# Block 1's recurrence: rows spread by transfers, a halved Fourier table, and the gate columns in the rotary key's tile

## The chip, the cores and the metric

The kernel is one program on one core of a Trainium2 chip. The metric is the device time of a whole execution, in microseconds; less is better.

## The reference

The network has a first part of two layers (width 1024, 512 positions), and a second part of two layers that the change doesn't touch. A layer of the first part is a gated feed-forward, a mixer, a second feed-forward and a gated embedding. The mixer is this:

```python
u = rmsnorm(h, mix_norm[i]) @ w_in[i]
c_q, c_kv, k_rope, m_x, m_v, m_o, m_if, f_in = split_cols(u, IN_SPLITS)
y_mla = mla_mixer(c_q, c_kv, k_rope, cos, sin, ...)           # 4 heads, latent attention
y_mlstm = mlstm_mixer(m_x, m_v, m_o, m_if, ...)               # 4 heads of 64, both directions
y_fnet = fnet_mixer(f_in, fnet_w[i], fnet_b[i])
y = jnp.concatenate([y_mla, y_mlstm, y_fnet], axis=-1)
h = h + y @ w_out[i]
```

`IN_SPLITS` is 384, 256, 64 (the rotary key), 256, 256, 256, 16 (the gates `m_if`: input and forget gate, two directions, four heads) and 256 (`f_in`). The mLSTM's chunked scan has a closed form over all 512 positions: a weight exp(D - m) on each pair of positions, with the running maximum m, and a denominator that is held above exp(-m):

```python
m_t = jnp.maximum(m_inter, jnp.max(D, axis=-1))
w_intra = jnp.exp(D - m_t[..., None])
s = jnp.einsum('bhtd,bhsd->bhts', qc, kc) * w_intra
h = numer / jnp.maximum(jnp.abs(denom), jnp.exp(-m_t))[..., None]
```

The Fourier mixer takes the real part of a two-dimensional transform, over the 512 positions and the 64 channels of a group, and a linear map per group:

```python
y = jnp.fft.fftn(zg, axes=(1, 3), norm='ortho').real.astype(z.dtype)
return jnp.einsum('bsgc,gce->bsge', y, w).reshape(B, S, FNET_WIDTH) + b
```

## The kernel before, in words

Activations lie transposed: features over the 128 partitions, the 512 positions along the free dimension. Float32 data are multiplied in one of two ways. In the large projections weights and activations are split into a high and a low part, and each product of 128x128 by 128x512 is three matmuls. Elsewhere plain float32 goes to TensorE, and one product shows as two records in the profile.

The weights of the large projections come through a ring (`weight_items`): 512 KB a tile, three raw buffers, four split ones. SyncE loads them in a fixed order, ScalarE makes the high part, VectorE the low part.

A layer's mixer has three stages around the change. A stage ends for all engines together.

**Projection** (`Project1`, at the end of the first stage and of the long stage between the layers). Eleven tiles of 128 output columns, each 24 matmuls over the whole input, then four tiles that give `m_v` and `f_in` with positions on the partitions ("the rows"). The tiles are cq (3), ckv (2), m_x (2), m_o (2), the rotary key twice (64 + 64 columns, so that it lies on both halves of the partitions), and the gates, at rows 0, 32, 64 and 96 of a tile of their own. VectorE scales each tile out of PSUM (`copied`; the last one `spread`). ScalarE then adds the gate biases (L1537, L1538) and scales half of the rows (L1470). SyncE loads `uq` and `ukv` for the next stage after the last ring tile.

**Attention** (`mixer1_attention`). It also makes the mLSTM's convolution, q and k, and its gate rows: the running sums and maxima are computed on 36 partitions and end in `rows_a`, `rows_m` (which holds -m) and `rows_t` (exp of -m-like thresholds), one row for each head and direction.

**Recurrence** (`mixer1_mlstm`). Eight groups (head pair p, direction d, head of the pair e), four steps each, 32 steps. Step j of a group handles 128 key positions against the queries that see them: 512, 384, 256 or 128 columns. For a step VectorE makes the argument (L2015: the row m, spread over all partitions, plus a column, at most 0), ScalarE takes the exponential (L1968), VectorE multiplies by the scores (L2024), GpSimd masks the diagonal square (L2052), and TensorE sums with the values (L1937). Four buffers `wgt` join them; VectorE works on the argument of step s and then the product of step s-1. Two groups make a pair q: ScalarE evacuates their sums (`evacuate`, L1948, L1949), VectorE bounds the denominator (`bound`, L1994, L1996), inverts it in four pieces between the steps (L2000), and GpSimd multiplies and adds (L2059, L2061, L2063). TensorE's own instruction order is written out by hand in the loop over the steps, with these placed between the sums:
- 16 score products of 64 rows (L1875), each copied to SBUF by ScalarE (L1880);
- 8 spreads (L1887): a product with a column of ones-in-one-row puts row m of a group on all 128 partitions of ps2 or ps3, where L2015 reads it;
- 4 threshold products (L1920) that spread two rows of `rows_t` over the halves of ps7, copied to SBUF by ScalarE (L1978);
- the Fourier mixer in ps4 (L1854, L1856, L1858): positions against a cosine and a sine table of 512 columns each (16 products), channels (4), the linear map (2), each result copied by ScalarE (L1865, L1867). A copy stands in ScalarE's order in the fourth step of each group.

After the last sums TensorE makes eight products that nobody reads (`idle_products`, L358), while VectorE finishes the last pair (L2035 to L2043).

Of the kernel before, what the change touches and what calls it, by code (L numbers as in the profile page):

```python
# [42 lines left out]
def constant_columns():  # L43
# [36 lines left out]
    out["dft_c"], out["dft_s"] = dc, ds  # L80
# [26 lines left out]
BLOCK1 = ("rot_mla", "from", "dft_c", "dft_s")  # L107
# [50 lines left out]
def program(nc, t, where, ctx):  # L158
# [295 lines left out]
    def weight_items():  # L454
# [1025 lines left out]
    class Project1(Project):  # L1480
# [3 lines left out]
        def __init__(self, st, l, m, x, source, space):  # L1484
            super().__init__(st, x, source, 11, S)
# [12 lines left out]
        def sp(self, sp):  # L1498
# [5 lines left out]
            sp.dma_start(ukv.rearrange("p k m -> p (k m)"), t["ukv"][self.l, :, :]).then_inc(self.next_landed, 16)  # L1504
            sp.wait_ge(self.next_landed, 32)

        def pe_after(self, pe, j):
# [6 lines left out]
            if j == 10:  # L1514
# [3 lines left out]
        def act(self, act):  # L1518
            y, cq, ckv, kr, mx, mo, gi, gf, vz, uq, ukv = self.m
            for j in range(self.count + 4):  # L1520
# [11 lines left out]
                if j == 8:  # L1532
# [3 lines left out]
            for rows_, bias, r in ((gi, "i_bias", 0), (gf, "f_bias", 64)):  # L1536
                A.activation(rows_[0:32, :], kr_tmp[r:r + 32, :], ACT.Identity, bias=col(self.l, c1, bias)[0:32, :])  # L1537
                A.activation(rows_[32:36, :], kr_tmp[r + 32:r + 36, ::-1], ACT.Identity, bias=col(self.l, c1, bias)[32:36, :])  # L1538
            self.act_rows(act, self.parts)

        def dve(self, dve):
            y, cq, ckv, kr, mx, mo, gi, gf, vz, uq, ukv = self.m
            dst = [cq[:, 0, :], cq[:, 1, :], cq[:, 2, :], ckv[:, 0, :], ckv[:, 1, :], mx[:, 0, 2:2 + S], mx[:, 1, 2:2 + S],
                   mo[:, 0, :], mo[:, 1, :], kr, kr_tmp]
            for j in range(self.count):
                if j == 0:
                    ring.low(dve, self.n0 + HL)
                    V.memset(mx[:, :, 0:2], 0.0)
                    V.memset(mx[:, :, S + 2:S + 4], 0.0)
                    for i in range(2):  # L1550
# [3 lines left out]
                V.tensor_tensor(dst[j], ps[j % 4][:, :], R[:, :], ALU.mult).then_inc(self.spread if j == 10 else self.copied, 1)  # L1554
# [8 lines left out]
                if j == 9:  # L1563
                    self.nq.invert(dve)
                    self.nq.dve_finish(dve)
                if j == 10:
# [7 lines left out]
    def mixer1_buffers():  # L1574
# [10 lines left out]
        part, spec, second = a.get(2, 2, S), a.get(2, S), a.get(2, S)  # L1585
        dft, fw = b.get(2, ST, S), b.get(2, P)
        return (yv, cq, ckv, kr, mx, mo, gi, gf, vz, uq, ukv), (part, spec, second, dft, fw)
# [5 lines left out]
    kr_tmp = arena[:, SPARE_AT:SPARE_AT + S]  # L1593

# [17 lines left out]
    def mixer1_attention(l, m, work):  # L1612
# [17 lines left out]
        with Stage() as st:  # L1630
# [9 lines left out]
                                                        st.sem("cols_done"))  # L1640

            @st.block.sync
            def _(sp):
                sp.dma_start(ws.rearrange("p a b m -> p (a b m)"), t["mqk"][l, :, :]).then_inc(landed, 16)

# [153 lines left out]
    def mixer1_mlstm(l, m, work, spectrum):  # L1799
# [4 lines left out]
        part, spec, second, dft, fw = spectrum  # L1804
# [5 lines left out]
        thr, larger = conv, absf  # L1810
# [8 lines left out]
        last_banks = (6, 6, 1, 0)  # L1819

# [8 lines left out]
        with Stage() as st:  # L1829
# [3 lines left out]
            m_spread, arg_ready, exp_ready = st.sem("m_spread"), st.sem("arg_ready"), st.sem("exp_ready")  # L1833
            weighted, wgt_ready = st.sem("weighted"), st.sem("wgt_ready")
            used, t_spread, thr_ready, dir_ready = st.sem("used"), st.sem("t_spread"), st.sem("thr_ready"), st.sem("dir_ready")
# [3 lines left out]
            def _(sp):  # L1839
                sp.dma_start(dft.rearrange("p a j s -> p (a j s)"), t["dft"]).then_inc(dft_landed, 16)  # L1840
                sp.dma_start(fw.rearrange("p a m -> p (a m)"), t["fnw"][l, :, :]).then_inc(dft_landed, 16)

            def fourier(pe, j, k):

                bank = ps[4][:, :]
                if k == 0:
                    if j:
                        pe.wait_ge(dft_copied, j)
                    else:
                        pe.wait_ge(dft_landed, 32)  # L1850
                c = j // 2 if j < 4 else j % 2
                last = ST - 1 if j < 4 else 1 if j < 6 else 0
                if j < 4:
                    mm = T.matmul(bank, vz[:, k, 384 + c * P:384 + (c + 1) * P], dft[:, j % 2, k, :], start=(k == 0), stop=(k == last))  # L1854
                elif j < 6:
                    mm = T.matmul(bank, C("dft_s") if k else C("dft_c"), part[:, c, k, :], start=(k == 0), stop=(k == last))  # L1856
                else:
                    mm = T.matmul(bank, fw[:, c, :], spec[:, c, :], start=True, stop=True)  # L1858
                if k == last:
                    mm.then_inc(dft_done, 1)  # L1860

            def fourier_copy(act, j):
                act.wait_ge(dft_done, j + 1)
                if j < 6:
                    ins = A.activation(part[:, j // 2, j % 2, :] if j < 4 else spec[:, j - 4, :], ps[4][:, :], ACT.Copy)  # L1865
                else:
                    ins = A.activation(y[:, j, :], ps[4][:, :], ACT.Identity, bias=col(l, c1, "fnet_b", j - 6))  # L1867
# [14 lines left out]
            def spread(pe, g):  # L1882

                p, d, e = groups[g]
                if g >= 2:
                    pe.wait_ge(arg_ready, ST * (g - 1))
                T.matmul(ps[2 + g % 2][:, :], pick(36, 32 * d + 2 * p + e), rows_m[0:36, :], start=True, stop=True) \  # L1887
                 .then_inc(m_spread, 1)

            @st.block.tensor  # L1890
            def _(pe):
                for g in range(2):
                    spread(pe, g)
                for m in range(4):
                    scores(pe, m)
                for s_, (g, j) in enumerate(steps):
# [5 lines left out]
                    if k == 0:  # L1902
                        fourier(pe, g, 0)
                    elif k == 1:
                        if g < 6:
                            fourier(pe, g, 1)
                        if 1 <= g < 7:
                            spread(pe, g + 1)
                    elif k == 2:
                        if g < 4:  # L1910
                            fourier(pe, g, 2)
                            fourier(pe, g, 3)
                    else:
                        if g < 4:
                            scores(pe, 8 + 2 * g)
                            scores(pe, 9 + 2 * g)
                        if e == 0:
                            if q:
                                pe.wait_ge(thr_ready, q)
                            T.matmul(ps[7][:, :], pick_pair(36, 5 * d + p), rows_t[0:36, :], start=True, stop=True).then_inc(t_spread, 1)  # L1920
# [40 lines left out]
            def _(act):  # L1961
                for m in range(4):
                    scores_copy(act, m)
                for s_, (g, j) in enumerate(steps):
# [9 lines left out]
                    if k == 0 and e == 1:  # L1974
                        act.wait_ge(t_spread, q + 1)
                        if q >= 2:
                            act.wait_ge(dir_ready, q - 1)
                        A.activation(thr[:, q % 2, :], ps[7][:, :], ACT.Copy).then_inc(thr_ready, 1)  # L1978
# [4 lines left out]
                    if k == 3:  # L1983
                        fourier_copy(act, g)
# [5 lines left out]
            def bound(dve, order, q):  # L1990

                dve.wait_ge(evacuated, 2 * q + 2)
                dve.wait_ge(thr_ready, q + 1)
                order.done(V.scalar_tensor_tensor(out=larger, in0=dens[q % 2], scalar=-1.0, in1=thr[:, q % 2, :],  # L1994
# [8 lines left out]
            def _(dve):  # L2003
                order = Order(dve, st.sem("dve_order"))
                for s_ in range(len(steps) + 1):
                    if s_ < len(steps):
# [3 lines left out]
                        if s_ % ST == 0:  # L2010
# [1377 lines left out]
```

## Time and profile before

| | |
|---|---|
| median of three runs | 3802.32 us (3802.03 to 3806.3) |
| profiled execution | 3797.43 us, its span 3795.7 us |
| mean granted clock of TensorE | 0.972 of full speed |
| busy: TensorE / VectorE / ScalarE / GpSimd | 3683.5 / 2212.1 / 1297.3 / 744.9 us |
| projection, layer 0 | 391.4 to 468.1 us of the span |
| attention, layer 0 | 468.1 to 561.95 us |
| recurrence, layer 0 | 561.95 to 644.2 us |
| recurrence, layer 1 | 1661.35 to 1742.1 us |

Times inside the execution are microseconds from the start of its span. "PE" is TensorE's matmuls and "PEld" its weight loads, "DVE" is VectorE, "ACT" ScalarE, "POOL" GpSimd, "SPq" SyncE's queue of transfers. The granted clock is a share of full speed, 2.4 GHz.

### The profile page before, as it was taken

To read this page: it belongs to the slowest core of one execution; us is meant where nothing else is said; L and a number is where in the kernel's file an instruction comes from. 1 tells how busy PE (TensorE), PEld (TensorE's weight loads), DVE (VectorE), ACT (ScalarE), POOL (GpSimd) and SP (SyncE) were. 2 spreads that over 40 slices of the span, in tenths; PEclk is the share of its full clock that TensorE was granted. 3 is DMA by queue.
4 is the path that set the end of the run, shared out by engine and by line. 5 is a ranking of instruction groups with operands and counts; after the bars stand their busy time and mean duration, and the time that the engine had idled before them with its cause. 6 is when DMAs were issued, how large, how long until landed. Compare 5 with 4: busy or idle time off the path is not lost. (4 is left out here: it accounts for less than half of the span.)

```text
span 3795.7 us, 41460 instructions
## 1 busy us (share of the span) xinstructions
PE 3683.5 (97%) x16570; PEld 2860.5 (75%) x16570; DVE 2212.1 (58%) x2936; ACT 1297.3 (34%) x1876; POOL 744.9 (20%) x448
## 2 busy tenths in 40 slices
PE   8999999999999999999999999999999999999999
PEld 6888744888878888546888876786888767867887
DVE  7655557655575555457755576565544556645444
ACT  3223235422242223334422344444222343543221
POOL 3432002244204330001434013120000020300000
PEclk9999999999999999999999999898999998989999
DMA  5443200444334443102444322002333220012332
GB/s 175 144 137 116 94 24 23 135 137 131 125 100 134 136 134 102 60 24 89 140 132 138 102 79 61 6 1 67 95 95 100 83 79 21 1 51 85 99 100 83
DMA packets 93087, 345.40 MB, mean 91 GB/s; under 512 B 10977, under 2 KB 11233, under 8 KB 92001
## 3 DMA queue, kind: packets, MB, share of 16 engines
q1 hardware_dynamic: 92896, 342.76, 28.2%
q8 instruction: 132, 2.16, 0.2%
q14 instruction: 59, 0.48, 0.0%
HBM read 340.62 MB, written 2.10 MB: 90 GB/s over the span
## 5 line engine op out<-in xcount | busy, mean ns | idle before, releaser
L412 ACT ACTIVATE w_hi<-raw 128x1024 fp32r<-128x1024 f32 (+2 forms) x540 | 558.5, 1037 | 1814.1 <-PE ps L336 1733.1
L334 PE MATMUL ps<-xs_hi,w_hi 128*128 128x512 f32 x2312 | 911.3, 394 | 2.5 <-DVE arena L1300 2.5
L336 PE MATMUL ps<-xs_hi,w_lo 128*128 128x512 f32 x2312 | 903.6, 391 | 0.0
L335 PE MATMUL ps<-xs_lo,w_hi 128*128 128x512 f32 x2312 | 903.4, 391 | 0.0
L422 DVE TENSOR_TENSOR w_lo<-raw,w_hi 128x1024 fp32r<-128x1024 f32 (+2 forms) x540 | 676.0, 1253 | 148.0 <-ACT w_hi L412 147.4
L334 PEld LDWEIGHTS ps<-xs_hi,w_hi 128*128 128x128 f32 x2312 | 436.3, 189 | 105.0 <-issue 14.9
L335 PEld LDWEIGHTS ps<-xs_lo,w_hi 128*128 128x128 f32 x2312 | 436.2, 189 | 93.8 <-issue 3.6
L336 PEld LDWEIGHTS ps<-xs_hi,w_lo 128*128 128x128 f32 x2312 | 436.2, 189 | 91.5
L334 PE MATMUL ps<-hd_hi,w_hi 128*128 128x512 f32 x1288 | 503.3, 391 | 1.5 <-DVE hd_lo L1037 1.5
L336 PE MATMUL ps<-hd_hi,w_lo 128*128 128x512 f32 x1288 | 501.2, 389 | 0.0
L335 PE MATMUL ps<-hd_lo,w_hi 128*128 128x512 f32 x1288 | 501.1, 389 | 0.0
L827 POOL TENSOR_SCALAR arena<-arena,parg 128x768 f32<-128x768 f32 x128 | 305.4, 2397 | 955.7 <-DMA arena<-in_ada 697.6
L1033 DVE TENSOR_TENSOR arena<-arena,ps 128x512 f32<-128x512 f32 x132 | 90.7, 687 | 355.4 <-PE ps L336 350.7
L334 PEld LDWEIGHTS ps<-hd_hi,w_hi 128*128 128x128 f32 x1288 | 241.7, 188 | 53.1 <-DVE hd_lo L1037 2.0
L335 PEld LDWEIGHTS ps<-hd_lo,w_hi 128*128 128x128 f32 x1288 | 241.8, 188 | 51.0 <-issue 1.0
L336 PEld LDWEIGHTS ps<-hd_hi,w_lo 128*128 128x128 f32 x1288 | 241.7, 188 | 50.2
L835 POOL TENSOR_TENSOR arena<-arena 128x768 f32<-128x768 f32 x112 | 224.5, 2004 | 9.6 <-POOL arena L833 0.6
L1028 DVE TENSOR_TENSOR arena<-ps,stream_rstd 128x512 f32<-128x512 f32 x132 | 91.2, 691 | 230.9 <-PE ps L336 230.5
L1059 DVE SCALAR_TENSOR_TENSOR arena<-ps,stream_rstd 128x512 f32<-128x512 f32 x96 | 66.4, 691 | 156.9 <-PE ps L336 156.1
L2190 POOL TENSOR_SCALAR arena<-arena,par 128x512 f32<-128x512 f32 x4 | 10.3, 2582 | 671.7 <-DVE arena L2392 671.3
L1062 DVE TENSOR_TENSOR stream<-stream,arena 128x512 f32<-128x512 f32 x144 | 112.3, 780 | 4.9
L334 PE MATMUL ps<-ys_hi,w_hi 128*128 128x512 f32 x256 | 101.4, 396 | 2.7 <-DVE w_lo L422 2.7
(480 smaller groups left out, 4624.0 us busy)
## 6 DMA issues: line engine op xcount, KB each, us to landing
raw<-in_ffn_gu SPq DMA_DIRECT2D x264, 512.0 KB, 3.8
arena<-in_ada SPq DMA_DIRECT2D x64, 768.0 KB, 5.7
raw<-in_ffn_dn SPq DMA_DIRECT2D x96, 448.0 KB, 3.3
raw<-in_in_t SPq DMA_DIRECT2D x60, 512.0 KB, 3.7
raw<-in_ffn_dn SPq DMA_DIRECT2D x48, 512.0 KB, 3.5
raw<-in_out SPq DMA_DIRECT2D x32, 512.0 KB, 3.8
raw<-in_pleg SPq DMA_DIRECT2D x16, 512.0 KB, 3.7
raw<-in_in_r SPq DMA_DIRECT2D x8, 512.0 KB, 3.9
```

Of the source, the lines that this page charges most:

```text
L334: T.matmul(bank, lhs_hi(k), rhs_hi(k), start=(first and k == 0), stop=False)
L335: T.matmul(bank, lhs_hi(k), rhs_lo(k), start=False, stop=False)
L336: mm = T.matmul(bank, lhs_lo(k), rhs_hi(k), start=False, stop=(last and k == kt - 1))
L412: A.activation(self.hi[:, n % HL, 0:size], raw[:, n % RAW, 0:size], ACT.Copy).then_inc(self.high_done, 1)
L422: V.tensor_tensor(self.lo[:, n % HL, 0:size], raw[:, n % RAW, 0:size], self.hi[:, n % HL, 0:size].bitcast(F32), ALU.subtract).then_inc(sel ...
L827: G.tensor_scalar(aw[:, e, :], aw[:, e, :], cond(k0 + e), None, ALU.mult).then_inc(self.scaled, 1)
L835: ins = G.tensor_tensor(a, a, aw[:, e, :], ALU.add)
L1028: V.tensor_tensor(gn[:, j % 2, :], ps[2 * (j % 2)][:, :], R[:, :], ALU.mult).then_inc(self.gate_read, 1)
L1033: V.tensor_tensor(hf[:, j % 2, :], gn[:, j % 2, :], ps[2 * (j % 2) + 1][:, :], ALU.mult).then_inc(self.up_read, 1)
L1059: V.scalar_tensor_tensor(out=tmp[:, o % 2, :], in0=ps[4 + o % 2][:, :], scalar=self.scales[o], in1=R[:, :], op0=ALU.mult, op1=ALU.mult).th ...
L1062: V.tensor_tensor(h[:, o, :], h[:, o, :], tmp[:, o % 2, :], ALU.add).then_inc(self.h_updated, 1)
L2190: G.tensor_scalar(cv[:, c, :], cx[:, c, 0:S], w_(0), None, ALU.mult).then_inc(self.tap, 1)
```

## The change

- The gates' 16 columns move into the second half of the rotary key's tile; the tile of gates goes, so the projection has ten tiles. The product gives the rotary key once; ScalarE copies it to both halves of the partitions. Four transfers of SyncE move four gate rows each to the partitions where they lay before (`gate_rows`), whose first 32 are set to zero by VectorE at the start of the projection.
- Eight transfers in the attention stage spread the eight rows of `rows_m` over 128 partitions of SBUF, five into tiles free by then and three, behind `copied` 14, into a new tile; the spreads of TensorE go, and L2015 reads SBUF.
- Eight transfers at the start of the recurrence spread `rows_t` over halves of `thr`; the threshold products and ScalarE's copies of them go. `bound` waits for all eight.
- The position transform uses one table of 512 columns: cosines of 257 frequencies and sines of 255 (8 products of 512 columns). The channel transform makes the lower 257 and the mirrored 255 positions from that, in eight products of 257 or 255 columns; ScalarE writes the mirrored part in reverse order. Banks ps4 and ps7 take turns.
- The 18 Fourier products stand at every 7/4th step, and ScalarE's copies one step behind the last product of each.

```diff
@@ weight_items
-            columns(t["in1_g"][l, :, :], 1)
@@ Project1
-            super().__init__(st, x, source, 11, S)
+            super().__init__(st, x, source, 10, S)
@@ Project1.sp
+            sp.wait_ge(self.spread, 1)
+            for g in range(2):
+                for d in range(2):
+                    r = HD + 2 * H * g + H * d
+                    sp.dma_start(gate_rows[g][32 * d:32 * d + H, :], kr_tmp[r:r + H, :]).then_inc(self.gates_moved, 16)
             sp.wait_ge(self.next_landed, 32)
@@ Project1.act
             act.wait_ge(self.spread, 1)
-            for rows_, bias, r in ((gi, "i_bias", 0), (gf, "f_bias", 64)):
-                A.activation(rows_[0:32, :], kr_tmp[r:r + 32, :], ...)
-                A.activation(rows_[32:36, :], kr_tmp[r + 32:r + 36, ::-1], ...)
+            for half in (slice(0, HD), slice(HD, P)):
+                A.activation(kr[half, :], kr_tmp[0:HD, :], ACT.Copy)
+            act.wait_ge(self.gates_moved, 64)
+            for rows_, bias, r in ((gi, "i_bias", gate_rows[0]), (gf, "f_bias", gate_rows[1])):
+                A.activation(rows_[0:32, :], r[0:32, :], ...)
+                A.activation(rows_[32:36, :], r[32:36, ::-1], ...)
@@ Project1.dve, at j == 0 ahead of the norm
+                    for rows_ in gate_rows:
+                        V.memset(rows_[0:32, :], 0.0)
@@ mixer1_attention, SyncE
+                sp.wait_ge(rows_ready, 3)
+                for g, dst in enumerate((soft, lf, F, a, M)):
+                    r = mlstm_row(g)
+                    sp.dma_start(dst, rows_m[r:r + 1, :].unsqueeze(1).to_broadcast([1, P, S])).then_inc(m_spread, 16)
+                sp.wait_ge(copied, 14)
+                for g in range(5, 8):
+                    r = mlstm_row(g)
+                    sp.dma_start(m_rows[:, g - 5, :], ...).then_inc(m_spread, 16)
+                sp.wait_ge(m_spread, 128)
@@ mixer1_mlstm, SyncE, behind dft and fw
+                for q in range(4):
+                    for e in range(2):
+                        r = mlstm_row(2 * q + e)
+                        sp.dma_start(thr[HD * e:HD * e + HD, q, :], ...).then_inc(t_spread, 16)
@@ mixer1_mlstm, TensorE
-                for g in range(2):
-                    spread(pe, g)
-                    if k == 0:
-                        fourier(pe, g, 0)
...
-                        if 1 <= g < 7:
-                            spread(pe, g + 1)
...
-                            T.matmul(ps[7][:, :], pick_pair(36, 5 * d + p), rows_t[0:36, :], ...).then_inc(t_spread, 1)
+                    if s_ in FOURIER_AT:
+                        fourier(pe, FOURIER_AT.index(s_))
+                if j < 2:
+                    mm = T.matmul(bank[:, :], vz[:, k, 384 + c * P:384 + (c + 1) * P], dft[:, k, :], ...)
+                elif j < 4:
+                    src = part[:, c, MID + 1:S] if k % 2 else part[:, c, 1:MID] if k else part[:, c, 0:MID + 1]
+                    dst = bank[:, MID + 1:S] if k >= 2 else bank[:, 1:MID] if k else bank[:, 0:MID + 1]
+                    lhs = C("dft_c") if k % 2 == 0 else C("dft_n") if k == 3 else C("dft_s")
+                    mm = T.matmul(dst, lhs, src, ...)
@@ mixer1_mlstm, ScalarE
-                        A.activation(thr[:, q % 2, :], ps[7][:, :], ACT.Copy).then_inc(thr_ready, 1)
...
-                    if k == 3:
-                        fourier_copy(act, g)
+                    if s_ in COPIED_AT:
+                        fourier_copy(act, COPIED_AT.index(s_))
+                    A.activation(spec[:, c, 0:MID + 1], bank[:, 0:MID + 1], ACT.Copy)
+                    ins = A.activation(spec[:, c, MID + 1:S], bank[:, S - 1:MID:-1], ACT.Copy)
@@ mixer1_mlstm, VectorE
-                        V.tensor_scalar(wgt[:, s_ % 4, r], ps[2 + g % 2][:, r], acol[:, j, rc:rc + 1], 0.0, ALU.add, ALU.min)
+                        V.tensor_scalar(wgt[:, s_ % 4, r], m_of[g][:, r], acol[:, j, rc:rc + 1], 0.0, ALU.add, ALU.min)
```

`FOURIER_AT` is `[7 * f // 4 for f in range(18)]`, `COPIED_AT` the steps behind its items 3, 7, 11, 15, 16 and 17, `MID` is 256. In the norm's waits of the projection (j == 7, 8, 9) the numbers fall by one where they counted from the end.

## Rows read from the trace of the kernel before

**Rows 1.** Windows, one a stage: length, busy us of each engine, clock, DMA share.

```profile
core 0: us, PE busy (x) PEld busy (x) DVE busy (x) ACT busy (x) POOL busy (x), PEclk, DMA share, GB/s
391.40:468.10 76.70, 74.32 (x326) 60.16 (x325) 38.12 (x42) 21.27 (x29) 0.00 (x0) 1.00 0.32 105
468.10:561.95 93.85, 88.43 (x246) 41.28 (x247) 53.45 (x113) 33.67 (x64) 2.26 (x4) 0.96 0.01 3
561.95:644.20 82.25, 77.59 (x192) 32.05 (x192) 53.35 (x97) 38.48 (x80) 19.93 (x36) 0.88 0.08 28
1661.35:1742.10 80.75, 74.98 (x192) 31.82 (x192) 53.21 (x97) 38.47 (x80) 19.93 (x36) 0.92 0.08 28
```

**Rows 2.** Timeline of the recurrence, VectorE and GpSimd: start, us, instruction, [idle before].

```profile
592.44 0.69 DVE L1994 SCALAR_TENSOR_TENSOR arena<-arena 128x512 f32<-128x512 f32 x1 [1.15 <-ACT arena L1949]
...
609.49 0.69 DVE L1994 SCALAR_TENSOR_TENSOR arena<-arena 128x512 f32<-128x512 f32 x1 [1.15 <-ACT arena L1949]
...
620.32 1.82 DVE L2024 TENSOR_TENSOR arena<-arena 128x512 f32<-128x512 f32 x1
...
623.60 0.90 DVE L1994 SCALAR_TENSOR_TENSOR arena<-arena 128x512 f32<-128x512 f32 x1
...
632.29 0.56 DVE L2024 TENSOR_TENSOR arena<-arena 128x384 f32<-128x384 f32 x1 [1.46 <-ACT arena L1968]
...
620.31 1.27 POOL L2061 TENSOR_TENSOR arena<-arena 128x512 f32<-128x512 f32 x1
```

**Rows 3.** Windows of the recurrence in layer 0, in four stretches.

```profile
561.95:589.90 27.95, 27.06 (x64) 10.69 (x65) 9.48 (x19) 11.88 (x25) 3.66 (x8) 0.82 0.22 80
589.90:607.00 17.10, 17.10 (x49) 6.99 (x48) 11.90 (x23) 9.35 (x20) 4.52 (x9) 1.00 0.00 0
607.00:623.60 16.60, 13.53 (x34) 4.71 (x32) 14.36 (x26) 10.51 (x21) 6.82 (x11) 1.00 0.00 1
623.60:644.20 20.60, 19.91 (x50) 9.66 (x50) 17.60 (x33) 6.74 (x16) 4.93 (x9) 0.75 0.00 0
```

**Rows 4.** Timeline of TensorE around the end of step 7.

```profile
589.59 0.49 PE L1937 MATMUL ps<-arena 128*128 128x128 f32 x2
589.92 1.02 PE L1854 MATMUL ps<-arena 128*128 128x512 f32 x2
590.78 1.02 PE L1937 MATMUL ps<-arena 128*128 128x512 f32 x2
```

**Rows 5.** Timeline of TensorE in the projection, the first and the 25th of 25 matmuls.

```profile
399.46 0.39 PE L334 MATMUL ps<-xs_hi,w_hi 128*128 128x512 f32 x1
...
404.90 0.39 PE L334 MATMUL ps<-xs_hi,w_hi 128*128 128x512 f32 x1
```

**Rows 6.** Timelines of VectorE and of the weight loads, start of the projection; a memset.

```profile
393.64 3.35 DVE L615 RECIPROCAL stream_rstd<-arena 128x512 f32<-128x512 f32 x1 [0.20 <-ACT arena L610]
...
397.78 0.97 PEld L1433 LDWEIGHTS ps<-consts,stream_squares 128*128 128x128 f32 x8 [0.73 <-DVE arena L1554]
...
480.68 0.48 DVE L1761 MEMSET arena<- 36x512 f32 x1 [0.17 <-DVE arena L1760]
```

**Rows 7.** Timelines of ScalarE and SyncE, end of the projection.

```profile
447.25 0.73 ACT L1537 ACTIVATE arena<-arena,par 32x512 f32<-32x512 f32 x1 [1.83 <-DVE arena L1554]
...
466.12 1.57 ACT L1470 ACTIVATE arena<-ps,rowsum 128x256 f32<-128x256 f32 x4 [15.93 <-PE ps L336]
...
449.22 0.43 SPq L1504 DMA_DIRECT2D arena<-in_ukv  x1
```

**Rows 8.** The page's transfers: KB of one, median us from issue to landing.

```profile
arena<-in_dft SPq DMA_DIRECT2D x2, 2048.0 KB, 7.4
...
arena<-in_ukv SPq DMA_DIRECT2D x2, 1024.0 KB, 8.8
...
arena<-in_mqk SPq DMA_DIRECT2D x2, 256.0 KB, 3.3
```

**Rows 9.** Groups by form: busy us and mean ns of one, then idle before.

```profile
L2015 DVE TENSOR_SCALAR arena<-ps,arena 128x512 f32<-128x512 f32 x8 | 5.8, 726 | 11.7 <-PE ps L1887 11.7
...
L1796 DVE TENSOR_SCALAR arena<-arena 128x512 f32<-128x512 f32 x16 | 7.8, 486 | 0.6
```

More of the change, by code:

```diff
@@ L104, in constant_columns @@
     return out
[L107 removed]
+BLOCK1 = ("rot_mla", "from", "dft_c", "dft_s", "dft_n")
 BLOCK2 = ("rot_win", "strict4", "levels", "window", "restart")
@@ L1553, in dve @@
                 dve.wait_ge(ring.used, self.n0 + j + 1)
-                V.tensor_tensor(dst[j], ps[j % 4][:, :], R[:, :], ALU.mult).then_inc(self.spread if j == 10 else self.copied, 1)
+                V.tensor_tensor(dst[j], ps[j % 4][:, :], R[:, :], ALU.mult).then_inc(self.spread if j == 9 else self.copied, 1)
                 if j:
@@ L1593, in program @@
     kr_tmp = arena[:, SPARE_AT:SPARE_AT + S]
+    gate_rows = [arena[:, SPARE_AT + (1 + g) * S:SPARE_AT + (2 + g) * S] for g in range(2)]
     def rotate(dve, order, x, turned, table, tmp):
@@ L1809, in mixer1_mlstm @@
         wgt = sp_.get(4, S)
-        thr, larger = conv, absf
+        larger = absf
+        m_of = [soft, lf, F, a, M] + [m_rows[:, i, :] for i in range(3)]
         dens, nums = [sp_.get(S), second[:, 0, :]], [sp_.get(S), second[:, 1, :]]
@@ L1819, in mixer1_mlstm @@
         last_banks = (6, 6, 1, 0)
+        FOURIER_AT = [7 * f // 4 for f in range(18)]
+        COPIED_AT = [FOURIER_AT[f] + 1 for f in (3, 7, 11, 15, 16, 17)]
+        MID = S // 2
         def head(a_, p, e, cols):
@@ L1901, in _ @@
                         scores(pe, 5 + 2 * s_)
[L1902 to L1920 removed]
+                    if s_ in FOURIER_AT:
+                        fourier(pe, FOURIER_AT.index(s_))
+                    if k == 3 and g < 4:
+                        scores(pe, 8 + 2 * g)
+                        scores(pe, 9 + 2 * g)
                     if k == 0:
@@ L2033, in _ @@
                     dve.wait_ge(evacuated, 2 * q + 2 + i)
-                    dve.wait_ge(thr_ready, q + 1)
-                    order.done(V.scalar_tensor_tensor(out=most, in0=den, scalar=-1.0, in1=thr[:, q % 2, cols],
+                    order.done(V.scalar_tensor_tensor(out=most, in0=den, scalar=-1.0, in1=thr[:, q, cols],
                                                       op0=ALU.mult, op1=ALU.max))
@@ L3092, in _ @@
             proj.dve(dve)
-    mixer1_attention(0, m1, work)
+    mixer1_attention(0, m1, work, spectrum[-1])
     parts = mixer1_mlstm(0, m1, work, spectrum)
@@ L3149, in _ @@
             proj.dve(dve)
-    mixer1_attention(1, m1, work)
+    mixer1_attention(1, m1, work, spectrum[-1])
     parts = mixer1_mlstm(1, m1, work, spectrum)
@@ L3315, in lay_out @@
     cq, ckv, kr, mx, mv, mo, mif, fin = [w[:, :, o[i]:o[i + 1]] for i in range(8)]
-    f["in1_t"] = tile_pairs(np.concatenate([cq, ckv, mx, mo, kr, kr], 2))
-    gates = np.zeros((L, D, P), np.float32)
-    for g in range(2):
-        for d in range(2):
-            r = 64 * g + 32 * d
-            gates[:, :, r:r + H] = mif[:, :, 8 * g + 4 * d:8 * g + 4 * d + 4]
-    f["in1_g"] = rows(gates)
+    rest = np.zeros((L, D, 48), np.float32)
+    f["in1_t"] = tile_pairs(np.concatenate([cq, ckv, mx, mo, kr, mif, rest], 2))
     f["in1_r"] = rows(np.concatenate([mv, fin], 2))
```

101 lines of the change are left out of this document (51 added, 50 removed).

## The prediction

> **What bounds the kernel now.** I read the table of windows first, one stretch for each stage that the change touches in layer 0, and the last of them again in layer 1 [rows 1]. The reader should compare TensorE's busy time with the length: 74.32 of 76.70 us in the projection, 77.59 of 82.25 in the recurrence (74.98 of 80.75 in layer 1), where VectorE has 53.35 and ScalarE 38.48. The clock granted to TensorE is a mean of 0.88 and 0.92 there. Then the timeline of the recurrence, which I cut where VectorE starts `bound` (L1994) [rows 2]: 30.5 us from 561.95 to 592.44 (A), 17.05 to 609.49 (B), 14.1 to 623.60 (C), 20.6 to the stage's last sum at 644.2 (D). In B TensorE has no gap, 17.10 of 17.10 us; in C, 13.53 of 16.60, it is no longer the bound, and VectorE with 14.36 nearly is [rows 3]. So work taken from TensorE is worth its full price in A and B and little in C and D, where VectorE has to be looked at instead.
>
> **The projection.** One weight tile of 24 products goes; 24 products lie between the two rows of the tile's timeline [rows 5]: 5.44 us. The phase has no gap, so -5.44 a layer. At its start two memsets of 32x512 are put ahead of VectorE's reciprocal. One of 36x512 takes 0.48 us, so they take 0.96; the reciprocal waited 0.20 for ScalarE anyway, and the other 0.76 go straight on, because the row-sum products, which need tile 0 copied, waited 0.73 already [rows 6]. +0.76 a layer (nothing, if they hid wholly behind ScalarE's square root).
> At its end the gates now lie in the rotary key's tile. ScalarE, released at 447.25 less 5.44 = 441.8, makes two copies of 64x512 (1.2 us by a 128x512 copy's 0.6), waits for four small transfers, and does its four gate rows (2.9 us). Behind it wait only its scaled row copies, which can't start before TensorE ends, at 466.12 less 5.44 = 460.7 [rows 7]. SyncE issues the four behind `uq` and `ukv`, at about 444.3. Queued behind these they land some 9 us later, by the 8.8 of `ukv` [rows 8], at 453, and ScalarE is ready at 456: covered by 4.7 us. Costed at nothing; if they landed another 9 us later, 4.3 a layer.
> Projection: -4.7 a layer, -9.4 in all.
>
> **The attention stage.** It gains eight broadcasts of 256 KB on SyncE's queue, 2 MB like the Fourier table, which landed in 7.4 us [rows 8]. The stage lasts 94 us and moves 3 GB/s [rows 1]; only the stage's end waits for them. Nothing, and still nothing if they were eight times dearer. 64 KB more of constants at the start: under 0.2 us, left out.
>
> **The recurrence.** A full 512-column product here is two records, 0.86 us from one start to the next [rows 4]. Gone are 8 spreads of m and 4 threshold products; of 22 Fourier products 18 are left, 8 of them half as wide, worth 14. 20 x 0.86 = 17.2 us a layer. ScalarE loses four threshold copies, which matters in D alone. Where TensorE's products go:
> A: before, 12 scores, 3 spreads, 1 threshold, 8 Fourier and sums worth 5: 29 x 0.86 = 24.9, measured 28.1 to the end of step 7 at 590.08 [rows 4]. After, 12 + 5 + 5 = 22: 18.9. The first Fourier product still waits for the table. With half the bytes, between `mqk`'s 3.3 us for 256 KB and the table's 7.4 for 2 MB [rows 8], it and `fnw` land about 6 us in, when six scores are just through: 1.2 us idle. Half clock cost up to 4 us here (the mean is 0.82 [rows 3]), less in layer 1; I put 1.5. Step 7 ends at 21.6. The evacuation up to `bound` keeps its 2.4 (590.08 to 592.44): 24.0 against 30.5, -6.5. With no half clock -8, with as much as before -4.
> B: TensorE needs 4 scores, 3 full and 2 half Fourier products and 5 of sums: 13 x 0.86 = 11.2 instead of 17.05. VectorE becomes the bound: it is busy 11.90 in this stretch [rows 3]. The argument instruction (L2015) read m from PSUM, 0.73 us at 512 columns; a tensor_scalar of this size from SBUF takes 0.49 [rows 9]. The four widths of a group make 2.5 times that 0.24, 1.2 a pair of groups, of which I take 1.0, as part of it overlaps the next instruction: 10.9 left. Waits that remain: 1.15 for the evacuation [rows 2], 0.4 for exponentials. And a new friction: VectorE's product at 620.32 took 1.82 us beside GpSimd's 1.27 us instruction [rows 2], against 0.69 usually. Each step's mask runs just when the next argument starts, and that now has an SBUF source. In half of the eight steps a reciprocal lies between; for the other four I take 0.2 each, 0.8 (bounds: nothing, and a whole mask of 0.46). B = 13.2, -3.85.
> The Trainium skill (SBUF — State Buffer, the section on the doors of SBUF) says that VectorE and GpSimd share a port pair as "an exclusive lock, not a bandwidth split", which VectorE needs in two-port modes and with two SBUF inputs. The slowed product agrees. By the rule each of the four meetings costs the rest of a mask, and B would be 14.2.
> C: VectorE-bound already: -1.0 (arguments), -0.7 (it waited for a spread), +0.8 (masks), +0.3 (evacuation): -0.6.
> D: -1.46 (at 632.29 VectorE waited for an exponential [rows 2], which stood behind the threshold copy, which stood behind TensorE), -0.7 (the last Fourier copy no longer stands ahead of the last evacuation), -0.5 (arguments), +0.4 (masks): -2.3.
> Layer 0: -13.2. Layer 1's stage is 1.5 shorter to start with, for a better clock: -11.7. Together -24.9, with the projection -34.3. The profiled execution took 3797.4 (its span 3795.7), so 3763; the median of the runs shown, 3802.3, is 4.9 above it, and against that the forecast is 3768.
>
> **The clock.** The stretch after the stage's start and the one behind TensorE's gap in C were granted 0.82 and 0.75 [rows 3]: for part of each, 1.2 of 2.4 GHz. After the change TensorE has 6 us of work in C and as much in D, against 13 of VectorE's, so it will pause all through, and I expect half clock in most of both. It then needs 12 against 13 and is just hidden. The eight idle products at the end take 6.9 us at full and 13.8 at half clock against VectorE's tail of 9: up to 4 us a layer.
>
> **Rivals.**
> 1. Half clock in A and B too. TensorE needs 30 us there, and each us at half clock costs 0.5. For it: layer 0's A. Against it: both are dense, and B stands at 1.00. With 15 us more of it a layer, and 2 for the idle products, +9.5 a layer: 3787.
> 2. The other side, slower: the clock stays at 1.2 GHz through the recurrence. TensorE's 43 us there become 86, with 3 at the start and 9.6 of tail 98 against 82.25 and 80.75: +34 and -9.4, 3826. It decides from a stage of 87 us on, which is all of A and B at half clock.
> The Trainium skill (TensorE: Matmul & The Clock Gate, the section on oscillation) tells of kernels in which TensorE falls back again and again as it idles between bursts; the trace agrees for one gap.
> 3. VectorE is the true bound and TensorE's work fills its waits: only the projection is left, 3793. Against it: VectorE waited 5 us in B, mostly for what stood behind TensorE.
> 4. No locks, evacuation hidden, no half clock in A: 22.5, 12, 12.3, 17, some 5.5 a layer less: 3757.
> 5. Gate transfers late, 4.3 a layer: 3777.
>
> **Chances.** The forecast (3760 to 3779) 0.55, rival 1 0.13, 2 0.03, 3 0.06, 4 0.18, 5 0.05. The range, 3750 to 3788, leaves out 2 and 3 and reaches over 4 and 1. A measurement of this kernel can tell about 0.2%, 7.6 us: faster 0.93, within 0.04, slower 0.03.
>
> **What would show it.** Ten projection tiles, the reciprocal with no wait before it; ScalarE's gate rows done before TensorE's rows; arguments at 0.49 us; step 7 done 21 to 22 us into the stage, `bound` 13 us apart; TensorE pausing in C at 1.2 GHz. Wrong, if VectorE's instructions grow beside the masks by more than 0.2 each, if the clock is low where TensorE is dense, or if the attention stage grows.

## The result, and the profile after

The changed kernel takes 3828.5 us (median of 4 executions, 3824.43 to 3831.43) against 3802.18 for the kernel before on the same chip. The ratio is 1.0074, with a 95% interval of 1.0059 to 1.0089: slower by 26 us, where 3768 was forecast and slower had been given a chance of 0.03. Its profiled execution took 3831.43 us, its span 3829.6, at a mean clock of 0.964.

Windows of the changed kernel come first, one a stage as in [rows 1]: projection, attention and (layer 0, then layer 1) the attention stage again. The columns are those of [rows 1].

```profile
core 0: us, PE busy (x) PEld busy (x) DVE busy (x) ACT busy (x) POOL busy (x), PEclk, DMA share, GB/s
388.00:465.20 77.20, 74.19 (x325) 59.81 (x323) 37.04 (x42) 22.32 (x30) 0.00 (x0) 1.00 0.30 98
465.20:570.50 105.30, 85.09 (x248) 40.22 (x248) 53.51 (x114) 33.66 (x64) 2.25 (x4) 0.94 0.66 23
...
1577.80:1682.80 105.00, 84.89 (x246) 39.95 (x246) 53.37 (x113) 33.66 (x64) 2.25 (x4) 0.94 0.67 23
```

The attention stage, costed at nothing, grew from 93.85 to 105.3 us. That the stage grows was one of the prediction's own signs of being wrong. Its last column but one is the sign to see: the DMA share went from 0.01 to 0.66 while only 23 GB/s moved. In the projection a share of 0.30 moves 98 GB/s. The transfers are long and carry little.

Next the recurrence of layer 0, cut at its start, at each `bound` (now L2012) and at its end, as in [rows 3].

```profile
570.44:611.67 41.23, 25.19 (x58) 9.35 (x58) 9.30 (x21) 13.68 (x28) 5.14 (x10) 0.75 0.86 54
611.67:626.27 14.60, 10.64 (x30) 5.03 (x31) 11.73 (x22) 7.82 (x17) 5.33 (x9) 0.77 0.00 1
626.27:639.64 13.37, 8.12 (x25) 4.77 (x24) 12.50 (x23) 6.94 (x15) 5.89 (x9) 0.87 0.00 0
639.64:657.40 17.76, 15.02 (x50) 7.13 (x49) 16.92 (x33) 6.80 (x17) 4.64 (x8) 1.00 0.00 1
```

B, C and D came out at 14.60, 13.37 and 17.76 us (forecast 13.2, 13.5 and 18.3). A took 41.23, not 24.0. TensorE was busy for 25.19 of it.

The timelines of VectorE, ScalarE, TensorE and SyncE's queue say what was waited for. For a queue, the figure behind the start is how long its issuing took.

```profile
570.44 0.82 DVE L2031 TENSOR_SCALAR arena<-arena 128x512 f32<-128x512 f32 x2 [21.76 <-PEq L243]
611.67 0.69 DVE L2012 SCALAR_TENSOR_TENSOR arena<-arena 128x512 f32<-128x512 f32 x1 [16.37 <-DMA arena<-arena]
...
554.85 0.60 ACT L1770 ACTIVATE arena<-ps 128x512 f32<-128x512 f32 x1 [2.84 <-PE ps L326]
...
570.43 2.08 PE L1922 MATMUL ps<-arena 64*128 64x512 f32 x4 [15.62 <-PEq L243]
...
446.90 2.67 SPq L1509 DMA_DIRECT2D arena<-arena  x4
465.42 0.35 SPq L1662 DMA_DIRECT2D arena<-in_mqk  x1
491.35 27.27 SPq L1666 DMA_DIRECT2D arena<-arena  x5
518.67 28.86 SPq L1670 DMA_DIRECT2D arena<-arena  x3
...
571.34 28.19 SPq L1876 DMA_DIRECT2D arena<-arena  x8
```

The eight spreads of m start at 491.35 and the stage can't end before the last has landed, at 570.4. That is 79 us for 2 MB, where the forecast leaned on 7.4; the last three issues took 28.86 us, 9.6 each. The last attention work, a copy of ScalarE, ends at 555.45, and TensorE stands for 15.6 us. The eight threshold spreads, half as large, start at 571.34 and land by 611.6, 5.0 us each. `bound` waits 16.37 us for them where it waited 1.15 for an evacuation before [rows 2]. Layer 1 repeats both: VectorE waits 21.80 us at the stage's end and 16.02 ahead of `bound`.

### The profile page after: what moved, and what is told of

Its sections match the earlier page's. It is cut to its first block and busy times, and to the rows that moved or that the text cites. A ratio compares the mean times of both kernels' runs of the same rounds, so it can differ in the third digit from the quotient of the medians.

```text
span 3829.6 us, 41240 instructions
## 1 busy us (share of the span) xinstructions
PE 3639.2 (95%) x16458; PEld 2842.6 (74%) x16458; DVE 2200.9 (57%) x2936; ACT 1290.9 (34%) x1870; POOL 743.9 (19%) x448
## 5 line engine op out<-in xcount | busy, mean ns | idle before, releaser
L422 DVE TENSOR_TENSOR w_lo<-raw,w_hi 128x1024 fp32r<-128x1024 f32 (+2 forms) x538 | 669.9, 1246 | 148.5 <-ACT w_hi L412 147.8
```

Of the source, the lines that this page charges most:

```text
L422: V.tensor_tensor(self.lo[:, n % HL, 0:size], raw[:, n % RAW, 0:size], self.hi[:, n % HL, 0:size].bitcast(F32), ALU.subtract).then_inc(sel ...
```

## The experiments

Two theories stood. **Port:** a spread reads its one source partition again for each destination, and one partition gives a fixed rate, whatever lies at the other end. **Destination or queue:** transfers within SBUF of this size are slow, or SyncE's queue is. All medians below are of whole executions; each ratio is to the kernel before, run beside it (medians 3795.01 to 3799.77).

**e1_tensor_rows: no spreads by transfer.** TensorE makes both sets of rows as before (L1887 and L1920 of the old kernel); ten tiles and the halved Fourier table stay. The transfers of both kinds go. The thresholds need bank ps7, so the Fourier products have ps4 alone again, which the lines below don't show.

```diff
-                    sp.dma_start(dst, rows_m[r:r + 1, :]...to_broadcast([1, P, S]))
+                T.matmul(ps[2 + g % 2][:, :], pick(36, ...), rows_m[0:36, :], ...)
+                T.matmul(ps[7][:, :], pick_pair(36, 5 * d + p), rows_t[0:36, :], ...)
```

> The changed kernel with both kinds of rows spread by TensorE again, as before the change; the projection with ten tiles and the halved Fourier products stay. Theory (the spreading transfers alone are slow, and each of the two stages waits for them once): both waits are gone, the attention stage ends 15 us earlier and the first bound of the recurrence waits for no transfer. The projection is worth -4.7 us a layer and the Fourier products 8 x 0.86 us, of which some 5 show: 3783 us. Rival (the rest of the change is slow, the new Fourier order above all): still above 3802.

Measured: 3781.3 us (10 executions, 3773.71 to 3795.11), ratio 0.9957 (0.9942 to 0.9972). Without the transfers the rest of the change gains 18 us, as expected. The loss lies in the spreads.

**e2_own_sources: the same transfers, each partition read once.** The spreads keep their number, size, queue and destinations, but each destination partition has its own source. The mLSTM's output is therefore not the reference's.

```diff
-                    sp.dma_start(dst, rows_m[r:r + 1, :].unsqueeze(1).to_broadcast([1, P, S]))
+                    sp.dma_start(dst, qn[:, 0, :])
-                        sp.dma_start(thr[HD * e:HD * e + HD, q, :], rows_t[r:r + 1, :]...)
+                        sp.dma_start(thr[HD * e:HD * e + HD, q, :], M[HD * e:HD * e + HD, :])
```

> The changed kernel with the same 16 transfers a layer of the same sizes at the same places, but each destination partition is filled from its own partition of another tile, not from one row: what the recurrence computes from them is not the mLSTM. Port theory (all packets are read from one partition, which gives 27 GB/s): each takes some 1 us instead of 9.6, no stage waits for them, and this run shows what the rest of the change is worth: 3760 to 3770 us. Rival (a fixed 75 ns a packet in the queue or in its issue, whatever the source): issues stay 9.6 and 4.8 us apart and the time stays at 3828.

Measured: 3766.57 us (one execution). SyncE's queue, e2:

```profile
495.27 3.14 SPq L1667 DMA_DIRECT2D arena<-arena  x5
499.23 1.76 SPq L1671 DMA_DIRECT2D arena<-arena  x3
...
562.21 4.99 SPq L1877 DMA_DIRECT2D arena<-arena  x8
```

Eight issues take 5 us where they took 56, and 256 KB land in 2.5 us. A transfer inside SBUF on this queue is not slow; reading one partition 128 times is. The theory of destination or queue falls.

**e5_ports: the rate by itself.** One transfer at a time, each issued when the last has landed; the times are those of layer 0, and layer 1 repeats them within 0.4 us. Spreads and thresholds then come from own sources, as in e2. The mLSTM's output is not the reference's.

```diff
+                sp.dma_start(soft, wide(r0)).then_inc(m_spread, 16)
+                sp.wait_ge(m_spread, 16)
+                sp.dma_start(lf[:, 0:256], wide(r0[:, 0:256])).then_inc(m_spread, 16)
...
+                sp.dma_start(flat, wide(qn[0:1, 0, :])).then_inc(m_spread, 16)
...
+                sp.dma_start(t["spare"]..., qn[0:4, 0, :].unsqueeze(1).to_broadcast([4, 32, S]))
...
+                sp.dma_start(t["spare"]..., qn[0:16:4, 0, :].unsqueeze(1).to_broadcast([4, 32, S]))
...
+                sp.dma_start(M, qn[:, 0, :]).then_inc(m_spread, 16)
```

> The changed kernel with the eight transfers of m replaced by measuring ones, each waited for before the next, so that the distance between two issues is the time of one (the fixed part, about 2 us, included); the recurrence then works on other data than its own, and its thresholds are filled partition by partition. In this order: 128 x 2 KB from one partition into SBUF; 128 x 1 KB from one partition; 128 x 2 KB from one partition into HBM; 32 x 2 KB from each of partitions 0 to 3 into HBM; the same from partitions 0, 4, 8 and 12; 128 x 2 KB from 128 partitions into SBUF. Port theory (27 GB/s for all that is read through one port of SBUF, and partitions 0 to 3 share one): about 11.6, 6.8, 11.6, 11.6, 4.4, 3 us. Rival 1 (the single partition is the limit, not a port shared by four): the fourth also 4.4. Rival 2 (a fixed cost of 75 ns a packet): the second also 11.6, and the last too. Rival 3 (the write side of a broadcast): the third short.

SyncE's queue, e5; the time of a transfer is the distance to the next row, and the table under it lists them in this order:

```profile
499.73 0.56 SPq L1668 DMA_DIRECT2D arena<-arena  x1
510.88 0.49 SPq L1670 DMA_DIRECT2D arena<-arena  x1
517.24 0.56 SPq L1672 DMA_DIRECT2D spare<-arena  x1
528.60 0.28 SPq L1674 DMA_DIRECT2D spare<-arena  x1
540.39 0.73 SPq L1676 DMA_DIRECT2D spare<-arena  x1
545.02 0.56 SPq L1678 DMA_DIRECT2D arena<-arena  x1
547.39 0.50 SPq L1680 DMA_DIRECT2D arena<-arena  x1
```

| what is read | bytes, to | us |
|---|---|---|
| one partition, 128 times 2 KB | 256 KB, SBUF | 11.15 |
| one partition, 128 times 1 KB | 128 KB, SBUF | 6.36 |
| one partition, 128 times 2 KB | 256 KB, HBM | 11.36 |
| partitions 0 to 3, 32 times each | 256 KB, HBM | 11.79 |
| partitions 0, 4, 8, 12, 32 times each | 256 KB, HBM | 4.63 |
| 128 partitions, once each | 256 KB, SBUF | 2.37 |

The first two rows differ by 4.79 us for 128 KB, which is 27.4 GB/s with some 1.6 us of latency. The destination does not matter. Four sources help only when they are spaced by four: 0 to 3 are as slow as one, so what limits them is shared by these four partitions, a port that serves a block. The Trainium skill (SBUF — State Buffer, the section on the DMA port swizzle) has partitions 0 to 3 on one of 16 ports and gives 27.6 GB/s for a transfer that touches them alone; the measured 27.4 agrees. The eight rows of the change lie on partitions 0 to 3 and 32 to 35. No run spaced them, so whether that alone would have helped is open.

**e4_through_hbm: one hop that has many ports.** The 72 rows are written to HBM once, and all sixteen spreads read HBM (the thresholds' edit is like the one shown).

```diff
+                sp.dma_start(t["rows"][0:36, :], rows_m[0:36, :]).then_inc(m_spread, 16)
+                sp.dma_start(t["rows"][36:72, :], rows_t[0:36, :]).then_inc(m_spread, 16)
+                sp.wait_ge(m_spread, 32)
-                    sp.dma_start(dst, rows_m[r:r + 1, :].unsqueeze(1).to_broadcast([1, P, S]))
+                    sp.dma_start(dst, t["rows"][r:r + 1, :].to_broadcast([P, S]))
```

> The changed kernel with both row tiles written to HBM once in the attention stage and every spread read from there, 128 (or 64) packets of 2 KB from one row of HBM. Port theory: the source port of SBUF is out of it, a spread takes 1 us or less, no wait: 3762 us. Packet theory: 3828. A third possibility, that one row of HBM is slow to read 128 times: in between.

Measured: 3762.69 us (3756.47 to 3765.58, 4 executions), ratio 0.9904 (0.9889 to 0.9918): 37 us faster than before, 66 faster than the change as made. Windows of e4 in layer 0, attention and then A to D, and its queue:

```profile
467.06:560.90 93.84, 88.42 (x246) 41.29 (x247) 53.44 (x113) 33.66 (x64) 2.26 (x4) 0.96 0.09 27
560.90:584.16 23.26, 20.12 (x56) 7.66 (x57) 9.31 (x22) 13.27 (x28) 5.16 (x10) 1.00 0.34 97
584.16:598.00 13.84, 10.46 (x33) 4.29 (x33) 11.61 (x23) 8.22 (x18) 5.51 (x9) 1.00 0.00 1
598.00:611.00 13.00, 7.96 (x24) 4.55 (x22) 12.08 (x22) 6.72 (x15) 5.88 (x9) 0.87 0.00 0
611.00:630.00 19.00, 15.21 (x50) 7.36 (x50) 17.27 (x33) 7.62 (x20) 4.66 (x9) 1.00 0.00 1
...
494.80 0.34 SPq L1664 DMA_DIRECT2D rows<-arena  x1
495.19 0.36 SPq L1665 DMA_DIRECT2D rows<-arena  x1
497.26 2.24 SPq L1669 DMA_DIRECT2D arena<-rows  x5
499.55 1.38 SPq L1673 DMA_DIRECT2D arena<-rows  x3
```

The attention stage is back at 93.84 us. The recurrence lasts 68.2 (560.90 to 629.1) where the working gave 69.0, 82.25 less 13.2. Everything else in the change is worth what the forecast said, or nearly.

**e3_two_steps: more source partitions inside SBUF.** A spread reaches 32 (thresholds 16) partitions first, and copies of those fill the rest. All eight spreads of m now wait for `copied` 14.

```diff
+                    sp.dma_start(dst[0:32, :], rows_m[r:r + 1, :]...to_broadcast([1, 32, S]))
+                    for i in range(1, 4):
+                        sp.dma_start(dst[32 * i:32 * i + 32, :], dst[0:32, :])
```

> The changed kernel with each spread in two steps: the row goes to 32 partitions (16 for the thresholds), and these are copied to the others in three transfers. Port theory: the first step costs 32 x 75 ns = 2.4 us (16 x 75 = 1.2), the copies under 0.5 each; the rows of m are all there 30 us after their start, before the attention stage ends, and the thresholds some 22 us into the recurrence, about when the first bound wants them: 3765 us. Packet theory: the same number of packets takes the same time, 3828 or more.

Measured: 3781.55 us (3757.64 to 3786.35, 9 executions), ratio 0.994 (0.9921 to 0.9959), 16 us above what was expected. SyncE's queue and `bound`, e3:

```profile
557.94 6.72 SPq L1878 DMA_DIRECT2D arena<-arena  x8
569.46 15.06 SPq L1884 DMA_DIRECT2D arena<-arena  x24
...
586.01 0.69 DVE L2020 SCALAR_TENSOR_TENSOR arena<-arena 128x512 f32<-128x512 f32 x1 [7.74 <-DMA arena<-arena]
```

The rows of m are in time: VectorE's wait at the stage's end is 7.08 us, as in e4. The thresholds are not. Their first step takes 11.5 us (557.94 to 569.46; 9.6 was expected), and then 24 copies cost SyncE 15.06 us of issuing, 0.63 each where under 0.5 was expected. `bound` waits 7.74 us, and 8.08 in layer 1, some 13.5 more than e4's 1.15 twice. That is near the 16, but it doesn't settle it: the execution with this trace took 3770.91 us, only 5.9 above the expected time, and its attention stages lasted 90.4 us (466.70 to 557.08) where e4's lasted 93.8.

**e6b_earlier_start: the same slow train, started sooner.** Four of the spreads go out as soon as the rows of m exist.

```diff
-                sp.wait_ge(rows_ready, 3)
+                sp.wait_ge(rows_ready, 2)
                 for g, dst in enumerate((soft, lf, F, a, M)):
+                    if g == 4:
+                        sp.wait_ge(rows_ready, 3)
```

> The changed kernel with the first four spreads of m released by the second pair of row copies instead of the third, 8.9 us earlier; the fifth still waits for the third. The train of eight transfers takes 79 us from the first issue at 491.4 to the stage's end at 570.4, against 8 x 9.6 = 77 of port time. If that train sets the end of the attention stage, it ends 8.9 us earlier in each layer: 3828 - 18 = 3811 us. If something else holds the end, no change, 3828.

Measured: 3814.55 us (3808.82 to 3817.15, 4 executions), ratio 1.0046 (1.003 to 1.0063). Queue and `bound`, e6b:

```profile
484.32 27.26 SPq L1668 DMA_DIRECT2D arena<-arena  x5
511.63 28.85 SPq L1672 DMA_DIRECT2D arena<-arena  x3
...
604.66 0.69 DVE L2014 SCALAR_TENSOR_TENSOR arena<-arena 128x512 f32<-128x512 f32 x1 [15.54 <-DMA arena<-arena]
```

The fifth waits as before, since its tile is still in use. The train leaves 17.6 us into the stage, where it was 26.2, and issues as slowly. The stage lasts 96.6 us (466.75 to 563.39), 8.7 less: all of the 8.6. In layer 1 both move by 6.8. The threshold wait stays, at 15.54. The stage's end follows the train's start one to one. The whole time gains 14 us by the medians and 11 by the ratios, where 18 was expected and the two stages show 15.5. Even with this start the stage is 2.8 us longer than before the change.

**e7_tensor_thresholds: only the thresholds back on TensorE.**

```diff
-                        sp.dma_start(thr[HD * e:HD * e + HD, q, :], rows_t[r:r + 1, :]...)
+                        T.matmul(ps[3][:, :], pick_pair(36, 5 * d + p), rows_t[0:36, :], ...)
```

> The changed kernel with the four threshold products of TensorE back (in a bank of their own) and the eight transfers of thresholds gone; those of m stay. The first bound no longer waits for a transfer (16.4 us in layer 0, 16.0 in layer 1), TensorE has one more product in the stretch ahead of it, and the attention stage still ends with the transfers, as in the changed kernel: 3828 - 2 x 15.4 = 3797 us. If the two waits were one and the same, the one in the attention stage would go as well: 3765.

Measured: 3799.83 us (3789.14 to 3814.64, 10 executions), ratio 1.0009 (0.9993 to 1.0025). VectorE, e7:

```profile
570.88 0.82 DVE L2035 TENSOR_SCALAR arena<-arena 128x512 f32<-128x512 f32 x2 [20.09 <-PEq L243]
...
597.57 0.69 DVE L2016 SCALAR_TENSOR_TENSOR arena<-arena 128x512 f32<-128x512 f32 x1 [1.15 <-ACT arena L1973]
```

The wait ahead of `bound` is 1.15 us again, the one at the stage's end remains. By medians the threshold transfers cost 3828.5 - 3799.8 = 29 us and the spreads of m the other 37 (3799.8 - 3762.7); by the ratios, 1.0074, 1.0009 and 0.9904, it is 25 and 40. The second figure also holds what TensorE's threshold products cost, which e4 doesn't have.

**e8_through_hbm_memsets: e4, with the memsets of the gate rows behind tile 5.**

```diff
-                    for rows_ in gate_rows:
-                        V.memset(rows_[0:32, :], 0.0)
+                if j == 5:
+                    for rows_ in gate_rows:
+                        V.memset(rows_[0:32, :], 0.0).then_inc(self.zeroed, 1)
```

> The kernel of the run through HBM with the two memsets of the gate rows moved from ahead of VectorE's first reciprocal to behind tile 5, SyncE waiting for them before it moves the gates. If they stood on the path to tile 0's copy, -0.8 us a layer, 1.6 us in all, which the time can hardly show and the trace can: the reciprocal starts 0.8 us earlier behind TensorE's square sum. 3761 us.

Measured: 3755.22 us (3755.16 to 3768.8, 4 executions), ratio 0.9897 (0.9875 to 0.992). Its interval overlaps e4's, so the whole time doesn't tell the two apart; the trace does. VectorE at the start of the projection, e8:

```profile
393.47 1.23 DVE L422 TENSOR_TENSOR w_lo<-raw,w_hi 128x1024 fp32r<-128x1024 f32 x1 [7.44 <-ACT w_hi L412]
...
395.47 3.35 DVE L614 RECIPROCAL stream_rstd<-arena 128x512 f32<-128x512 f32 x1 [0.20 <-ACT arena L609]
```

The reciprocal starts 2.00 us after L422, in e4 2.80 (393.69 to 396.49): the memsets cost 0.80, forecast 0.76. Of the versions run it has the lowest median, 44 us below the kernel before.

**e9_m_by_tensor: e8, but m by TensorE, read from PSUM.**

```diff
-                    sp.dma_start(dst, t["rows"][r:r + 1, :].to_broadcast([P, S]))
+                T.matmul(ps[2 + g % 2][:, :], pick(36, ...), rows_m[0:36, :], ...)
```

> The kernel of the last run (thresholds through HBM, memsets moved) with the rows of m spread by TensorE again and read from PSUM, as before the change. By the prediction's terms this gives back per layer 8 x 0.86 = 6.9 us of TensorE's work, of which 2.6 in the stretch to the first bound count in full, and 1.0 a pair for the arguments in the three stretches that VectorE bounds: about 6 us a layer, 3755 + 12 = 3767 us. Rival (VectorE's collisions with GpSimd, which a PSUM source avoids, eat the gain of the SBUF source): only the 2.6, 3760.

Measured: 3768.06 us (median of four executions; three lie from 3766.17 to 3768.65, the fourth, 5820.75, is left out of the ratio, and without it the median is 3767.46), ratio 0.992 (0.9904 to 0.9937). By the medians without that execution TensorE's spreads are 12 us dearer than those through HBM, by the ratios 9, and the intervals overlap. The traces lean the same way: from its start to the idle products the recurrence is 8.5 us longer than in e8 in layer 0 and 2.7 in layer 1, 11 together. The clock up to the first `bound` differs the same way, 0.87 against e8's 1.00 in layer 0, and 1.00 against 0.85 in layer 1. Likely, not settled.

## Why the prediction was wrong

**The attention stage: wrong, and the first half of the miss.** "Nothing, and still nothing if they were eight times dearer" rested on the Fourier table's 7.4 us for 2 MB [rows 8]. That load goes from HBM to all 128 partitions; here each transfer reads its one partition 128 times over, at 27.4 GB/s (e5). The train lasts 79 us, 10.7 times the 7.4. The second error was the measure: the 94 us of the stage, in which 79 would have fitted. The rows exist only from 491.35 on, 26 us in, and the stage's other work ends 90 us in (555.45), which leaves 64. VectorE's wait at the stage's end is 21.76 us, in e4 7.1 by the same row: 14.7 us a layer. The stage grew by only 11.4, since up to 555.45 TensorE was granted 1.00 throughout, where before it was granted 0.83 from 468.1 to 478 and from 508 to 518, and e4 much the same.

**The thresholds: a term that the sum lacked.** Four products and four copies were taken off, and the eight transfers that replace them never costed. Their train lasts 40 us (571.34 to 611.6) and starts with the recurrence, and `bound` wants it after 24. Its wait grew by 16.37 - 1.15 = 15.2 us in layer 0 and by 14.9 in layer 1. The stretch grew by more: A is as long as the train, 41.2 us, and 18.0 longer than the 23.3 of e4. The other 2.8 are hidden in it. VectorE came to `bound` at 595.30, 24.9 us in, where e4 has 22.1, as TensorE was granted 0.50 from 570.44 to 580 behind its standstill. B then took 0.8 us longer than in e4. So the recurrence is 87.0 us against 68.2, 18.8 more.

Together, by the lengths of the stages against e4: 2 x 11.4 in attention, 18.8 and 18.9 in the recurrences (layer 1 measured to the idle products), 60.5 of the 65.8 us between the profiled executions (3831.43 and 3765.58). The other 5 lie outside these stages and are not explained.

**The projection: right.** Before, from the sum product (L605, at 390.97) to the rows (466.1) it is 75.15 us; after, 392.83 to 463.3, 70.5: -4.65, forecast -4.7. (The windows of the two tables start at different places, so their lengths, 76.70 and 77.20, don't compare.) Timeline of ScalarE after, against [rows 7]:

```profile
444.45 1.27 ACT L1542 ACTIVATE arena<-arena 64x512 f32<-64x512 f32 x2 [1.83 <-DVE arena L1564]
456.02 0.72 ACT L1545 ACTIVATE arena<-arena,par 32x512 f32<-32x512 f32 x1 [10.29 <-DMA arena<-arena]
...
463.31 1.57 ACT L1469 ACTIVATE arena<-ps,rowsum 128x256 f32<-128x256 f32 x4 [4.37 <-PE ps L336]
```

The four gate transfers land 9.1 us after their issue (forecast 9), and 4.37 us of cover are left (forecast 4.7).

**The recurrence: right in its sum, less so in its parts.** In e4, where nothing waits for a spread, A is 23.3 us (24.0), B 13.8 (13.2), C 13.4 (13.5) and D 17.7 (18.3), by `bound` at 584.16, 597.99 and 611.36. The 644.2 that the working calls the stage's last sum is the end of the eight idle products and of VectorE's tail, and so are the 629.1 of e4; the forecast of D holds for that end. The last sum itself is done at 637.1. B shows VectorE as the bound, with 11.61 busy of 13.84, and TensorE at 10.46 (11.2 by its count). The argument at 512 columns takes 446 ns from SBUF against 726 from PSUM [rows 9].

**The meetings with GpSimd: right in their sum, wrong in what meets what.** VectorE's 11.61 us in B of e4 are 0.7 above the 10.9 that the working left without them, where 0.8 was put. Two misses cancel in that. Where nothing meets them, the arguments of the four widths fell from 0.65, 0.52, 0.39 and 0.25 us to 0.39, 0.32, 0.25 and 0.19, which is 1.3 us a pair and not 1.0. But the dearest meeting was not counted. These are VectorE and GpSimd in B and C of e4:

```profile
588.38 0.32 DVE L2034 TENSOR_SCALAR arena<-arena 128x384 f32<-128x384 f32 x1
...
590.08 0.25 DVE L2034 TENSOR_SCALAR arena<-arena 128x256 f32<-128x256 f32 x1
...
592.62 0.57 DVE L2034 TENSOR_SCALAR arena<-arena 128x384 f32<-128x384 f32 x1
593.41 1.71 POOL L2077 TENSOR_TENSOR arena<-arena 128x512 f32<-128x512 f32 x1
593.92 1.35 DVE L2034 TENSOR_SCALAR arena<-arena 128x256 f32<-128x256 f32 x1
...
607.68 1.13 DVE L2034 TENSOR_SCALAR arena<-arena 128x384 f32<-128x384 f32 x1 [0.85 <-PE ps L1963]
```

Beside a mask the argument of 384 columns took 0.57 us for 0.32, near the 0.2 that was taken. Beside GpSimd's multiplication of 512 columns (L2077) the one of 256 took 1.35 for 0.25, and ended 0.15 us behind it: 1.1 us in a single meeting. Summed over B, the eight arguments took 4.00 us before and 3.84 in e4, so this meeting ate most of what the SBUF source gives there. In C it is one of 384 columns, 1.13 us beside another such multiplication (L2079). The Trainium skill (SBUF — State Buffer, the section on the doors) has the port pair locked for the whole instruction. The 1.35 agrees. Whether the 0.25 more beside a mask is the rest of that mask, these rows can't tell; by the rule the working had B at 14.2, and it came out at 13.84.

**The half clock in C and D: wrong.** TensorE paused all through C, busy for 7.96 of 13.00 us, and was still granted 0.87, so 1.2 GHz for some 3.4 us of it, and 1.00 in D. Its cost is small, as C is VectorE's (12.08 busy): TensorE was granted 0.50 from 604 to 607, and the argument at 607.68 then waited 0.85 us for one of its sums. The idle products ran at full clock, 7.0 us, so nothing of the "up to 4 us" came. Rival 2 named almost the measured time, 3826, but by a clock at 1.2 GHz through the recurrence. The measured excess is waits on transfers, and without them (e4, layer 0) that clock is 1.00 in three of four stretches. So the nearness is chance.

## What to carry to other kernels

Price a broadcast out of SBUF by what its source is read for, not by the bytes that land: one partition gives 27 GB/s, so 128 x 2 KB take 9.6 us in a train and 11 alone. Send such rows through HBM once, or spread them with TensorE. Measure the cover of a transfer from the moment its source exists to the moment its reader wants it, and let every operation that the diff adds appear in the sum, the replacement of one removed above all.

## What the runs showed of the hardware

- Partitions 0 to 3 share one source port: 256 KB read from the four together took 11.79 us, from one alone 11.36, and from 0, 4, 8 and 12 together 4.63.
- The DMA share counts a slow transfer as busy: 0.88 to 0.92 of all engines' time at 27 to 29 GB/s in ten-microsecond slices of the changed attention stage.
- Behind slow transfers the issuing is slow too, and SyncE stands: eight issues of 256 KB spreads took 56 us, the same number from many ports 5. Each small issue still cost 0.63 us in e3.
- A standstill of TensorE can cost more than its length. In e7 it stood 13.95 us at the end of the attention stage and was granted 0.50 from 570.88 to 578. With nothing to wait for at `bound`, A took 26.7 us there against 23.3 in e4; one product of 0.86 more is in it, so the lower clock cost some 2.5 us, an estimate from these rows. In the changed kernel the same loss lay hidden behind the threshold transfers.
- An SBUF-to-SBUF argument of VectorE took 1.35 us instead of 0.25 beside a 512-column multiplication of GpSimd; beside a 128x128 mask one took 0.57 instead of 0.32.
